# Expert gates of eight tokens a group, in two PSUM banks each, in place of four tokens in one

**Profiler page.** One profiled execution on the slowest core, in us unless ns is written; L12 is line 12 of the kernel. 1 busy time (PEld: TensorE's weight loads), 2 busy tenths in 40 slices (PEclk: granted clock), 3 DMA queues, 4 the chain that ended last, 5 costly groups with the idle time before them and its releaser, 6 DMA issues.

```text
span 1321.6 us, 21971 instructions
## 1 busy us (share of the span) xinstructions
PE 1264.2 (96%) x8311; PEld 1099.7 (83%) x8311; DVE 1030.3 (78%) x2279; ACT 596.0 (45%) x1105; POOL 233.0 (18%) x180
## 2 busy tenths in 40 slices
PE   5988999988999999999999999999999999999997
PEld 5577865576698669999999999999988888888886
DVE  5587896686767688999778888889877777777776
ACT  1434693545343625566554444444443333334332
POOL 0353000360000005688830000000000000000001
PEclk9999999999999999999999999999999999999999
DMA  9877632856579336455544444444566565566662
GB/s 357 300 235 265 241 136 65 290 210 217 218 277 350 113 127 225 147 194 196 182 157 152 143 153 147 158 146 158 169 202 194 196 194 194 192 192 194 193 195 103
DMA packets 92382, 256.82 MB, mean 194 GB/s; under 512 B 9472, under 2 KB 16896, under 8 KB 91904
## 3 DMA queue, kind: packets, MB, share of 16 engines
q1 hardware_dynamic: 59728, 195.91, 44.6%
q10 hardware_dynamic: 32560, 59.66, 12.7%
HBM read 254.47 MB, written 1.06 MB: 193 GB/s over the span
## 4 chain that ended last, share of the span: by engine, by line
PE 72%; DVE 12%; POOL 4%; DMA 4%; ACT 3%; issue 3%; SPq 1%; DVEq 0%; ACTq 0%; POOLq 0%
PE bank L1813 27%; PE bank L1820 26%; PE bank L693 5%; PE bank L2100 4%; PE bank L1189 3%; POOL head_ms L824 2%; DVE arena L434 2%; DMA arena<-in_w_in 2%; DVE u_lo L685 2%; PE bank L801 1%; DMA arena<-in_nsa_w_in 1%; ACT arena L980 1%; DVE v_lo L685 1%; DVE arena L972 1%; PE bank L928 1%
## 5 line engine op out<-in xcount | busy, mean ns | idle before, releaser
L1813 PE MATMUL bank<-h_hi,u_hi 128*128 128x256 f32 x632 | 179.8, 285 | 1.1 <-ACT arena L1938 1.1
L1813 PE MATMUL bank<-h_lo,u_hi 128*128 128x256 f32 x632 | 176.1, 279 | 0.0
L1813 PE MATMUL bank<-h_hi,u_lo 128*128 128x256 f32 x632 | 176.1, 279 | 0.0
L1813 PEld LDWEIGHTS bank<-h_hi,u_hi 128*128 128x128 f32 x632 | 118.8, 188 | 1.3 <-issue 1.3
L1813 PEld LDWEIGHTS bank<-h_hi,u_lo 128*128 128x128 f32 x632 | 119.4, 189 | 0.0
L1813 PEld LDWEIGHTS bank<-h_lo,u_hi 128*128 128x128 f32 x632 | 119.4, 189 | 0.0
L2196 ACT ACTIVATE u_hi<-raw 128x1024 fp32r<-128x1024 f32 x64 | 68.0, 1062 | 104.3 <-PE bank L1820 104.3
L2257 POOL TENSOR_SCALAR raw<-raw 128x1024 f32<-128x1024 f32 x1 | 3.6, 3552 | 625.0 <-DMA raw<-in_final_g 625.0
L2196 ACT ACTIVATE v_hi<-raw 128x1024 fp32r<-128x1024 f32 x64 | 68.0, 1062 | 101.1 <-PE bank L1820 101.1
L1813 PE MATMUL bank<-h_hi,v_hi 128*128 128x256 f32 x392 | 110.9, 283 | 0.0
L1813 PE MATMUL bank<-h_lo,v_hi 128*128 128x256 f32 x392 | 109.0, 278 | 0.0
(11 more groups left out here) (285 smaller groups left out, 3428.1 us busy)
## 6 DMA issues: line engine op xcount, KB each, us to landing
raw<-in_u SPq DMA_DIRECT2D x128, 512.0 KB, 3.4
raw<-in_v SPq DMA_DIRECT2D x128, 512.0 KB, 4.3
arena<-in_ada_t SPq DMA_DIRECT2D x80, 512.0 KB, 4.9
arena<-in_ada_w SPq DMA_DIRECT2D x12, 512.0 KB, 11.8
raw<-in_nsa_w_in ACTq DMA_DIRECT2D x3, 2048.0 KB, 11.9
arena<-in_moba_w_in ACTq DMA_DIRECT2D x3, 2048.0 KB, 13.3
arena<-in_w_in ACTq DMA_DIRECT2D x3, 2048.0 KB, 10.3
arena<-in_w_query ACTq DMA_DIRECT2D x3, 2048.0 KB, 10.5
```

The costliest lines, as they stand in the source:

```text
L1813: last = pe.matmul(zbank[k].t[:, 0:S], u[:, c, :], h[:, c, :], start=n == 0, stop=n == 3 * DC - 1)
```

**Starting point.**

- time, median of 3 runs: 1327.58 us (1321.44 to 1330.52)
- the profiled execution: its time: 1322.88 us
- the profiled execution: its span: 1321.6 us
- PE busy (share of the span): 1264.2 us (96%)
- DVE busy: 1030.3 us (78%)
- ACT busy: 596.0 us (45%)
- POOL busy: 233.0 us (18%)
- gate matmuls in the trace (L2100), first and last start: 675.1 us, 953.0 us
- share of PE bank L1813 (`z_product`) in the chain that ended last: 27%
- share of PE bank L2100 (`gate_matmuls`) in it: 4%

**Task.**

```python
def chunk(xc):
    qh = (xc @ w_query).reshape(PEER_CHUNK, PEER_HEADS, PEER_QDIM)
    s1 = jnp.einsum('thd,hnd->thn', qh[..., :PEER_HALF], sub_keys[:, 0])
    s2 = jnp.einsum('thd,hnd->thn', qh[..., PEER_HALF:], sub_keys[:, 1])
    v1, i1 = lax.top_k(s1, PEER_TOPK)
    v2, i2 = lax.top_k(s2, PEER_TOPK)
    cand = (v1[..., :, None] + v2[..., None, :]).reshape(PEER_CHUNK, PEER_HEADS, PEER_TOPK * PEER_TOPK)
    vs, ci = lax.top_k(cand, PEER_TOPK)
    e1 = jnp.take_along_axis(i1, ci // PEER_TOPK, axis=-1)
    e2 = jnp.take_along_axis(i2, ci % PEER_TOPK, axis=-1)
    idx = e1 * PEER_KEYS + e2
    g = jax.nn.softmax(vs, axis=-1)
    z = jnp.einsum('td,thkd->thk', xc, u_experts[idx])
    a = jax.nn.gelu(z) * g
    return jnp.einsum('thk,thkd->td', a, v_experts[idx])
```

**Change tried.** A group has eight tokens, and there are 32 groups in place of 64. A group's gates fill two banks, so three groups have banks in place of six, and the copy and the multiplication are done once for each of the two banks, four tokens at a time. The one-hot matrices keep two buffers, each twice as large, in regions that this stage does not otherwise use. Between two groups of gates there are now two or three `u` products, where there were one or two.

```diff
-TOK = 4
+TOK = 8
...
-    one_hot = split["v"][0][1][:].rearrange("p (k j n) -> p k j n", k=2, j=TOK)
-    weighted = raw_all[:, 3, :].rearrange("p (k j n) -> p k j n", k=2, j=TOK)
+    one_hot = [part.rearrange("p (j n) -> p j n", j=TOK) for part in quad[3]]
+    weighted = [[raw_all[:, 3, j * P:(j + 1) * P] for j in range(TOK)],
+                [gate_row[0][:, (4 + j) * P:(5 + j) * P] for j in range(4)] + [causal[:, 0:P], causal[:, P:S], ones[:], ident[:]]]
...
-    def gate_bank(g):
-        return banks[2 + g % 6]
+    def gate_bank(g, half):
+        return banks[2 + 2 * (g % 3) + half]
...
-        ve.tensor_tensor(one_hot[:, k], iota_w, hkT[:, 0, g * TOK:(g + 1) * TOK].unsqueeze(2).broadcast_to([P, TOK, P]),
+        ve.tensor_tensor(one_hot[k], iota_w, hkT[:, 0, g * TOK:(g + 1) * TOK].unsqueeze(2).broadcast_to([P, TOK, P]),
                          ALU.is_equal).then_inc(s_one, 1)
         for j in range(TOK):
             t = g * TOK + j
-            last = ve.tensor_scalar(weighted[:, k, j, :], iota_k[:], hkT[:, 1, t:t + 1], hkT[:, 2, t:t + 1], ALU.is_equal,
+            last = ve.tensor_scalar(weighted[k][j], iota_k[:], hkT[:, 1, t:t + 1], hkT[:, 2, t:t + 1], ALU.is_equal,
                                     ALU.mult)
...
-        if g >= 6:
-            pe.wait_ge(s_gc, g - 5)
-            pe.wait_ge(s_gx, g - 5)
+        if g >= 3:
+            pe.wait_ge(s_gc, g - 2)
+            pe.wait_ge(s_gx, g - 2)
         for j in range(TOK):
-            last = pe.matmul(gate_bank(g).t[:, j * P:(j + 1) * P], one_hot[:, g % 2, j, :].bitcast(F32),
-                             weighted[:, g % 2, j, :], start=True, stop=True)
+            last = pe.matmul(gate_bank(g, j // 4).t[:, j % 4 * P:(j % 4 + 1) * P], one_hot[g % 2][:, j, :].bitcast(F32),
+                             weighted[g % 2][j], start=True, stop=True)
...
-        src, dst = gates_of(g, z_before[g], PK)
         ac.wait_ge(s_gm, g + 1)
-        ac.activation(dst, src, ACT.Copy).then_inc(s_gc, 1)
+        for half in range(2):
+            src, dst = gates_of(g, half, z_before[g], PK)
+            last = ac.activation(dst, src, ACT.Copy)
+        last.then_inc(s_gc, 1)
...
-        src, dst = gates_of(g, 0, z_before[g])
         ve.wait_ge(s_gelu, z_before[g] + 2)
         ve.wait_ge(s_gc, g + 1)
-        ve.tensor_tensor(dst, src, dst, ALU.mult).then_inc(s_gx, 1)
+        for half in range(2):
+            src, dst = gates_of(g, half, 0, z_before[g])
+            last = ve.tensor_tensor(dst, src, dst, ALU.mult)
+        last.then_inc(s_gx, 1)
```

More of the change, by code:

```diff
@@ L2095, in gate_matmuls, with gates_of @@
         pe.wait_ge(s_weighted, g + 1)
-        if g >= 6:
-            pe.wait_ge(s_gc, g - 5)
-            pe.wait_ge(s_gx, g - 5)
+        if g >= 3:
+            pe.wait_ge(s_gc, g - 2)
+            pe.wait_ge(s_gx, g - 2)
         for j in range(TOK):
-            last = pe.matmul(gate_bank(g).t[:, j * P:(j + 1) * P], one_hot[:, g % 2, j, :].bitcast(F32),
-                             weighted[:, g % 2, j, :], start=True, stop=True)
+            last = pe.matmul(gate_bank(g, j // 4).t[:, j % 4 * P:(j % 4 + 1) * P], one_hot[g % 2][:, j, :].bitcast(F32),
+                             weighted[g % 2][j], start=True, stop=True)
         last.then_inc(s_gm, 1)
-    def gates_of(g, lo, hi):
-        return gate_bank(g).t[:].rearrange("p (k e) -> p e k", k=TOK)[:, lo:hi, :], mat[:, lo:hi, g * TOK:(g + 1) * TOK]
+    def gates_of(g, half, lo, hi):
+        t = g * TOK + 4 * half
+        return gate_bank(g, half).t[:].rearrange("p (k e) -> p e k", k=4)[:, lo:hi, :], mat[:, lo:hi, t:t + 4]
     def gate_copy(g):
-        src, dst = gates_of(g, z_before[g], PK)
         ac.wait_ge(s_gm, g + 1)
-        ac.activation(dst, src, ACT.Copy).then_inc(s_gc, 1)
+        for half in range(2):
+            src, dst = gates_of(g, half, z_before[g], PK)
+            last = ac.activation(dst, src, ACT.Copy)
+        last.then_inc(s_gc, 1)
     def gate_multiply(g):
-        src, dst = gates_of(g, 0, z_before[g])
         ve.wait_ge(s_gelu, z_before[g] + 2)
         ve.wait_ge(s_gc, g + 1)
-        ve.tensor_tensor(dst, src, dst, ALU.mult).then_inc(s_gx, 1)
+        for half in range(2):
+            src, dst = gates_of(g, half, 0, z_before[g])
+            last = ve.tensor_tensor(dst, src, dst, ALU.mult)
+        last.then_inc(s_gx, 1)
     past_count, zpast_used = [0], [0, 0]
```

**After the run.** Slower: a run takes 0.79% more time than it did.

The kernel with groups of eight takes 1334.87 us (median of 7 runs, 1332.99 to 1343.02), the kernel before 1325.01 us beside it (7 runs, 1321.44 to 1330.52). The ratio is 1.0079, with a 95% interval of 1.0058 to 1.0099: slower by 0.8%, about 10 us.

What follows compares the result with a forecast made beforehand. TensorE was taken to bound the stage. Waits of 16 x 0.5 = 8 us, perhaps 1.5 us at the first group and under 1 us at the end were put at about +9 us: 1336 us, range 1325 to 1345.

Steps and rivals of the forecast that it cites:

- TensorE bounds the stage and gains nothing: In the u product stage TensorE is busy all 50.00 us; eight tokens' gates take 2 x 0.89 = 1.78 us, 32 times.
- VectorE's saving: One one-hot instruction fewer saves VectorE about 0.15 us a pair of groups, off the path.
- The length of the burst and the wait: Behind eight tokens' gates, VectorE's 4.0 us burst makes u's low part ready after 6.0 us; third product wants it after 5.6.
- Early 0.4, late 0.8 us: TensorE's wait in each group with three products: about 0.4 us early in the stage, 0.8 us late; some 16 such groups.
- The start, 1.5 us: The first group adds perhaps 1.5 us: eight weighted matrices must be written before it and the low parts come late.
- the end, under 1 us: The end of the stage adds under 1 us.
- The u fetch: The fetch of u follows the low part and may add a little; no size given.
- The sum: Waits of 16 x 0.5 = 8 us, perhaps 1.5 at the first group, under 1 at the end: about +9 us, 0.7%.
- The other side: VectorE's burst fits by a few tenths, TensorE stays packed, fewer hand-overs leave 1326 us; no chance of its own given.
- The window: Before the third product wants the low part of u, TensorE has two products: 2 x 2.8 = 5.6 us after the gates.

**Why the prediction came out right.**

I had predicted 1336 us, +9 us, within 1325 to 1345. The time is 1334.87 us, +9.9 us. The mechanism is the one predicted; that the size is so close is partly luck, as errors in the terms cancel.

**The main cause.** TensorE waits 15 times for the low part of a `u` block, because VectorE first does the multiplication and the one-hot writes of a group of eight. The waits are 8.4 us in the trace after and none before, and the stage (from the end of the transposes of the expert keys to the end of the last `u` product) is 10.28 us longer. With nothing moved but those one-hot writes behind the next low part, the kernel took 1327.95 us, the stage was 10.7 us shorter than after the change, and no such wait was left.

**TensorE bounds the stage and gains nothing.** Right: a group's gates went from 0.89 to 1.80 us, with half as many groups. VectorE's saving, said to be off the path, was 5.5 us of busy time over the kernel (1030.3 to 1024.8 us), and bought nothing.

**The length of the burst and the wait.** I had said that the low part comes 6.0 us behind the gates (0.7 to the start, 4.0 of burst, 1.2 for the low part, 0.1 to hand over). It is 5.90 us in mid-stage: 0.67, 4.08 and 1.15. I had said that the third product wants it 5.6 us behind them, which is too late: TensorE's weight loads run 0.3 us ahead of its matmuls (the first one behind the gates starts at 811.42, the gates end at 811.71), and the third product's turn comes after 5.4 us. I had said 16 waits of 0.5 us, 8 us. It is 14 of about half a microsecond in the view of waits, 7.1 us, and 14 cycles (five products and two groups of gates) longer by some 0.64 us each (18.19 against 17.55), 9.0 us, plus the first wait of 1.3 us.

The difference between 0.5 and 0.64 had no term in the prediction. Half of it is the 0.07 us that the view leaves out of each wait: the weight load behind one starts 0.69 us behind the load before it, where 0.12 is usual. Summed over all 15 waits, what exceeds 0.12 is 9.5 us of the stage's 10.28. Another 0.5 us is in the products: 26 of the stage's 86 took 2.62 us from first to last weight load before and 21 after, the others 2.71, under the same granted clock of 1.00 in mid-stage; the cause of that is open.

**Early 0.4, late 0.8 us.** This step missed. I had let the wait double over the stage. The cycles hardly grow, 18.13 us at the start and 18.25 at the end. The multiplication does grow with the number of finished blocks, but the copies ahead of it shrink with them, as they hold the blocks still to come. At the start and at the end of the stage, from the chain of the kernel after:

```profile
703.09 0.43 ACT arena L2115
...
703.61 0.65 DVE arena L2124 x2
```

```profile
939.15 0.21 ACT arena L2115
...
939.46 1.19 DVE arena L2124 x2
```

The multiplication gains 0.54 us. The second copy gives back 0.22, and as much again comes from the time between the gates and its start, in which the first copy runs: it falls from 0.35 to 0.13 us. From the end of the gates to the low part it is 5.85 us at 702.74 and 5.96 at 939.02.

**The start, 1.5 us, and the end, under 1 us.** The first wait is 1.3 us. At the end, nothing: from the last `u` product to the next matmul it is 3.43 us in both kernels. The u fetch, said to add a little, shows no wait of TensorE in the kernel after (ScalarE waits for it once, 0.3 us). In another kernel, with groups of four in pairs, two fetches that came 1.0 us late were followed by waits of TensorE of 0.7 and 1.1 us; with the hand-over in halves three late ones, 2.9 us together, were followed by none in that view.

**The sum.** It was written as +9 us, but its terms make more: 8 and 1.5 are 9.5, with up to 1 us for the end, and the 0.4 to 0.8 us of one wait average 0.6, not 0.5. The stage grew by 10.28 us. The window that was put 0.2 us too long and the missing 0.07 us of each wait were offset by a low part that came 0.1 us sooner, 15 waits in place of 16 and an end that cost nothing. The 1336 us also stand on the 1327.58 us of three runs of the kernel before; over seven runs its median is 1325.01.

**The other side.** I had named a burst that just fits, with 1326 us. That is a real neighbour: with each group handed over in two halves, so that the copy of the first four tokens ran under the gate matmuls of the other four, the burst began 0.06 us before the gates ended instead of 0.67 behind them, and the kernel took 1325.45 us, 0.24% over the kernel before. With the burst 0.52 us shorter (two of the eight weighted matrices left out) it took 1328.03 us; with it 0.52 us longer, 1344.64 us. The change had missed its window by a little over half a microsecond, 14 times.

**What stays open.** Three variants keep the burst ahead of the low part and shorten it (two matrices left out), start it sooner (hand-over in halves) or do it in pairs of groups of four (1327.86 us). Their stage is 2.95, 2.07 and 2.86 us longer than before, of which 1.3 to 2.0 us are waits that the view names. The weight loads that start more than 0.12 us behind the one before account for 2.9, 1.9 and 2.8 us: in all three the burst only nearly fits. The kernel that moves the one-hot writes has a stage as short as before and yet a median 3.4 us over the kernel before, with an interval that holds no difference; whether anything is behind it was not settled.

**What to carry to other kernels.**

An engine that is not saturated (VectorE was busy 40 of 50 us in the kernel after) can still hold up the one that is: what counts is the longest run of work that stands ahead of what the critical engine needs next, against the time that engine can go on without it. Making groups larger doubles that run and the hand-overs that open it; so compare it with the window in the trace first. If it does not fit, place the urgent instruction ahead of the burst, or hand the group over in parts: either one took back 8 to 11 us of the stage here, without making the groups smaller.

**What the runs showed of the hardware that I had not expected.**

The first eight weighted matrices took four times as long as the later ones. The kernel before has this too: its first four took 5.37 us and the next four 3.19, later ones 1.11. GpSimd's timeline and VectorE's, at the start of the stage in the kernel after:

```profile
675.16 2.40 POOL L1870 TENSOR_TENSOR v_lo<-raw,v_hi 128x1024 fp32r<-128x1024 f32 x1
677.78 2.40 POOL L1870 TENSOR_TENSOR u_lo<-raw,u_hi 128x1024 fp32r<-128x1024 f32 x1 [0.22 <-ACT u_hi L1864]
```

```profile
672.85 8.44 DVE L2089 TENSOR_SCALAR raw<-iota_k,hkT 128x128 f32<-128x128 f32 x8
681.22 1.21 DVE L2085 TENSOR_TENSOR v_lo<-iota_k,hkT 128x1024 fp32r<-128x1024 f32 x1
```

Eight writes take 8.44 us here and 2.12 to 2.14 later on. GpSimd is making its own low parts beside them, until 680.2 us; the longest single write of the eight has 2.446 us, and a GpSimd instruction 2.40. This agrees with the Trainium skill, page "SBUF — State Buffer", section "Who interferes with whom": a VectorE `tensor_scalar` in a 2-port mode and a GpSimd instruction take turns on one shared port pair, and the loser waits for the whole instruction. That this is the mechanism was not tried apart here, and no run shows whether these writes use such a mode. It makes the start late: the second set of one-hot matrices is written only from 681.22 us on, the first low part starts 14.0 us into the stage, and the first wait of TensorE is 1.3 us where the later ones are 0.5. With groups of four in pairs the first eight matrices took as long (5.28 and 3.18 us, in two sets), but only these eight stood ahead of the first low part and not sixteen; it started 10.6 us into the stage, and the first groups had no wait.
